# Three-layer mixer forward pass: norms and the weight tiles around them by halves of the tokens

## Chip, cores and metric

The kernel runs on one core of one Trainium2 chip. The metric is device time in microseconds (us) of that core, median of several runs.

## What is computed

A row of 256 tokens by 1024 features goes through two blocks with a mixer and a SwiGLU each, and a third block with three attention branches. The parts that matter here are the norm and what stands on both sides of it:

```python
def rms_norm(x, g):
    y = xf * lax.rsqrt(jnp.mean(xf * xf, axis=-1, keepdims=True) + EPS)
    return (y * g.astype(jnp.float32)).astype(x.dtype)

for i in range(DEPTH):                       # DEPTH = 2
    h = rms_norm(x, norm_mix[i])
    x = x + mixer_i(h, ...)                  # conv and pooling; then sparse attention and conformer
    x = x + swiglu(rms_norm(x, norm_ffn[i]), ffn_gate[i], ffn_up[i], ffn_down[i])
h = rms_norm_2(x, ln_g_2)                    # third block: three attention branches, then x + ...
```

Each norm needs the whole feature row of a token, but no other token.

## The kernel before

Tokens lie on the 128 partitions in two halves (i = 0, 1). All weights stream through as 150 tiles of 1 MB (128 x 2048 fp32). SyncE loads a tile into `raw`, ScalarE copies it to `whi` in the reduced type (`split_hi`, L374), VectorE makes the rest `wlo` (`split_lo`, L382), and TensorE forms each product of two fp32 operands from three reduced matmuls, hi·hi, hi·lo and lo·hi (`product`, L396). There are three slots (SPLIT) for `whi`/`wlo`; a slot is free when TensorE has counted the tile in `tile_used`.

There are five stages: mix0, ffn0, mix1, ffn1 and the third block (blk2). Each starts with a norm, numbered e = 0 to 4. A tile comes in two kinds. A *feature* tile (`mm_feature`, L410, and the gate and up tiles of `ffn_pe`, L579 to 589) has 128 x 128 pieces of the weight as the stationary operand and `hhi`/`hlo` of all 256 tokens as the moving one: 48 matmuls of 256 columns. A *token* tile or a *rows* tile (`mm_rows`, L423, and the tiles of blk2) has 128 tokens as the stationary operand and 512 weight columns moving: 24 matmuls of 512 columns, 12 for each half of the tokens.

Between two stages the order, written out by hand and tied by semaphores, is this. TensorE multiplies the old stage's last two rows tiles, both halves of the tokens in each, and counts `rows_done` at the end of each quarter of the last one. VectorE adds the four quarters to `x` (`add_x`, L492). ScalarE squares and sums each half (L445), GpSimd raises the sum to the power -1/2 (L462), the scaled rows `xn` come from VectorE for half 0 (L466) and from ScalarE for half 1 (L450), TensorE transposes them into PSUM (`norm_pe`, L483), and ScalarE and VectorE form `hhi` (L455) and `hlo` (L479) in eight pieces of 256 columns. Only then does the first tile of the next stage start, each of its first eight steps waiting for `h_lo` (`wait_h`, L406). The first two tiles of the new stage are split before or during the norm. For e = 1 to 3 these are feature tiles, for e = 4 token tiles; e = 0 stands at the start of the program with no stage before it.

Of the kernel before, what the change touches and what calls it, by code (L numbers as in the profile page):

```python
# [15 lines left out]
F32 = mybir.dt.float32  # L16
# [108 lines left out]
def build(nc, a, out):  # L125
    ctx = ExitStack()
    with ctx:
# [242 lines left out]
        total_tiles = N_B2 + 55  # L370

# [34 lines left out]
        def wait_h(pe, e, k, bank=0):  # L406

            pe.wait_ge(h_lo, KC * e + max(k + 1, 2 * (bank - 4) + 2))

        def mm_feature(n, bank, norm=None):  # L410
# [3 lines left out]
            for f in range(2):  # L414
                for k in range(KC):
                    c = slice(f * P, f * P + P)
                    if f == 0 and norm is not None:
                        wait_h(nc.tensor, norm, k, bank)
                    mm = product(ps[:, bank, f * T:(f + 1) * T], hi[:, k, c], lo[:, k, c],
                                 hhi[:, k, :], hlo[:, k, :], k == 0, k == KC - 1)  # L420
            mm.then_inc(tile_used, 1)

        def mm_rows(n, lhs_hi, lhs_lo, k0, first, last, bank=0):  # L423


            hi, lo = w_parts(n, 2)
            for i in range(NT):
                for h in range(2):
                    for k in range(2):
                        tok, c = slice(i * P, i * P + P), slice(h * 512, h * 512 + 512)  # L430
                        mm = product(ps[:, bank + 2 * i + h, :], lhs_hi[:, k0 + k, tok], lhs_lo[:, k0 + k, tok],
                                     hi[:, k, c], lo[:, k, c], first and k == 0, last and k == 1)
                    if last and 2 * i + h < 3:
                        mm.then_inc(rows_done, 1)
            return mm

        def norm_act(act, e, v0):
            act.wait_ge(x_landed, 16)  # L440
            act.wait_ge(eps_set, 2)
            for i in range(NT):
# [21 lines left out]
        def norm_dve(dve, e, v0):  # L464
# [10 lines left out]
            else:  # L475
                split_lo(dve, (N_FFN0, N_MIX1, N_FFN1, N_B2)[e - 1] + 1)
            for k in range(KC):
                dve.wait_ge(h_hi, KC * e + k // 2 * 2 + 2)
                nc.vector.scalar_tensor_tensor(hlo[:, k, :], ps[:, 4 + k // 2, (k % 2) * T:(k % 2 + 1) * T],  # L479
                                               vec[:, v0 + k:v0 + k + 1], hhi[:, k, :].bitcast(F32),  # L480
                                               ALU.mult, ALU.subtract).then_inc(h_lo, 1)

        def norm_pe(pe, e):  # L483
            for i in range(NT):
                pe.wait_ge((xn_ready, xn1_ready)[i], e + 1)
                for k in range(KC):
                    c = (k % 2) * T + i * P
                    mm = nc.tensor.transpose(ps[:, 4 + k // 2, c:c + P], xn[:, i, k * P:(k + 1) * P], ident[:, :])
                    if i and k % 2:
                        mm.then_inc(xn_T, 1)  # L490

        def add_x(dve, e, last_tile, bank=0):  # L492

            for j in range(4):
                i, h = j // 2, j % 2
                if j < 3:
                    dve.wait_ge(rows_done, 3 * e + j + 1)
# [3 lines left out]
                nc.vector.tensor_tensor(xs, xs, ps[:, bank + j, :], ALU.add).then_inc(x_added, 1)  # L501
# [33 lines left out]
        def ffn_act(act, l, n):  # L535
            def step(c, i):
# [7 lines left out]
                split_hi(act, g + 3 + (1 if c else 0), i)  # L544
                act.wait_ge(gu_ready, i * 2 + (FSTEPS * l + c + 1))
                nc.scalar.activation(ghi[:, c % 2, :, :], gu[:, c % 2, :, :], ACT.Copy).then_inc(gu_hi, 1)
            steps_of(act, step, lambda: split_hi(act, n + 34))

        def ffn_dve(dve, l, n):
            def step(c, i):  # L550
# [9 lines left out]
                split_lo(dve, g + 3 + (1 if c else 0), i)  # L560
# [3 lines left out]
            steps_of(dve, step, lambda: None)  # L564
            add_x(dve, 2 * l + 1, n + 3 * FSTEPS)

        def ffn_pe(pe, l, n):
            def down(c, i, first=False):
# [155 lines left out]
        def mix1_pe(pe):  # L724
            mm_feature(CONF[0][0], 0, 2)
            mm_feature(CONF[0][1], 1)
            for t in range(2):
                for half in range(2):
# [75 lines left out]
            for m in STEPS1:  # L804
# [1470 lines left out]
```

## Time and profile before

| | us |
|---|---|
| median of 3 runs | 1100.98 |
| the runs | 1100.46 to 1286.97 |
| profiled execution, its own time | 1110.08 |
| span of the profiled execution, first to last instruction | 1108.3 |
| TensorE matmul busy / weight load busy | 1030.8 / 916.6 |
| VectorE / ScalarE / GpSimd busy | 613.7 / 492.9 / 194.7 |

The profiled execution is 9.1 us (0.8%) above the median; differences are worked out inside it and then set against the median. Matmul durations overlap in the records, so what one matmul costs is read from the distance between starts.

### The profile page before, as it was taken

To read this page: it belongs to the slowest core of one execution; us is meant where nothing else is said; L and a number is where in the kernel's file an instruction comes from. 1 tells how busy PE (TensorE), PEld (TensorE's weight loads), DVE (VectorE), ACT (ScalarE), POOL (GpSimd) and SP (SyncE) were. 2 spreads that over 40 slices of the span, in tenths; PEclk is the share of its full clock that TensorE was granted. 3 is DMA by queue.
4 is the path that set the end of the run, shared out by engine and by line. 5 is a ranking of instruction groups with operands and counts; after the bars stand their busy time and mean duration, and the time that the engine had idled before them with its cause. 6 is when DMAs were issued, how large, how long until landed. Compare 5 with 4: busy or idle time off the path is not lost.

```text
span 1108.3 us, 16443 instructions
## 1 busy us (share of the span) xinstructions
PE 1030.8 (93%) x6750; PEld 916.6 (83%) x6750; DVE 613.7 (55%) x830; ACT 492.9 (44%) x688; POOL 194.7 (18%) x185
## 2 busy tenths in 40 slices
PE   5998999999898888879999998999999999699998
PEld 5987999999788677669999997777777778699996
DVE  4764554454587694345454455455655555755664
ACT  5335444344444443444344344455554545345452
POOL 0006910000122021100000000333442503400000
PEclk9998999999898795699999999999999999899999
DMA  8653565656554320034655665454435543544260
GB/s 277 197 174 115 190 190 184 194 185 192 162 183 150 114 75 2 1 113 142 195 186 175 194 212 172 147 171 134 143 123 171 159 146 107 160 154 136 93 227 39
DMA packets 120273, 168.61 MB, mean 152 GB/s; under 512 B 6356, under 2 KB 89364, under 8 KB 120212
## 3 DMA queue, kind: packets, MB, share of 16 engines
q1 hardware_dynamic: 119776, 167.58, 47.0%
q8 instruction: 42, 0.69, 0.2%
q10 hardware_dynamic: 436, 0.19, 0.1%
q14 instruction: 19, 0.16, 0.0%
HBM read 165.29 MB, written 2.46 MB: 151 GB/s over the span
## 4 chain that ended last, share of the span: by engine, by line
PE 83%; DVE 6%; ACT 5%; POOL 3%; issue 2%; DMA 1%; SPq 0%; DVEq 0%; ACTq 0%; POOLq 0%
PE ps L397 25%; PE ps L399 24%; PE ps L398 24%; PE ps L635 3%; PE ps L609 2%; PE ps L623 2%; ACT scratch_sb L673 1%; DVE scratch_sb L1097 1%; DVE wlo_sb L386 1%; POOL sinv_sb L462 1%; PE ps L785 1%; ACT whi_sb L380 1%; POOL scratch_sb L1986 1%; DMA scratch_sb<-conf_dw 1%; POOL b_inv_sb L1980 1%
## 5 line engine op out<-in xcount | busy, mean ns | idle before, releaser
L386 DVE TENSOR_TENSOR wlo_sb<-raw_sb,whi_sb 128x2048 fp32r<-128x2048 f32 x150 | 345.2, 2301 | 220.7 <-ACT whi_sb L380 220.6
L380 ACT ACTIVATE whi_sb<-raw_sb 128x2048 fp32r<-128x2048 f32 x150 | 287.0, 1914 | 201.2 <-PE ps L399 198.1
L397 PE MATMUL ps<-hhi_sb,whi_sb 128*128 128x256 f32 x1088 | 310.0, 285 | 11.0 <-DVE qkl_sb L1867 7.2
L398 PE MATMUL ps<-hlo_sb,whi_sb 128*128 128x256 f32 x1088 | 308.1, 283 | 0.0
L399 PE MATMUL ps<-hhi_sb,wlo_sb 128*128 128x256 f32 x1088 | 307.5, 283 | 0.0
L397 PEld LDWEIGHTS ps<-hhi_sb,whi_sb 128*128 128x128 f32 x1088 | 209.2, 192 | 14.8 <-DVE wlo_sb L386 7.4
L398 PEld LDWEIGHTS ps<-hlo_sb,whi_sb 128*128 128x128 f32 x1088 | 209.2, 192 | 0.8
L399 PEld LDWEIGHTS ps<-hhi_sb,wlo_sb 128*128 128x128 f32 x1088 | 209.0, 192 | 0.0
L397 PE MATMUL ps<-whi_sb,hhi_sb 128*128 128x512 f32 (+1 forms) x336 | 135.0, 402 | 1.5 <-DVE hlo_sb L479 1.4
L398 PE MATMUL ps<-wlo_sb,hhi_sb 128*128 128x512 f32 (+1 forms) x336 | 131.1, 390 | 0.0
L399 PE MATMUL ps<-whi_sb,hlo_sb 128*128 128x512 f32 (+1 forms) x336 | 131.1, 390 | 0.0
L397 PE MATMUL ps<-whi_sb,yhi_sb 128*128 128x512 f32 (+1 forms) x288 | 113.7, 395 | 7.3 <-DVE qkl_sb L1214 4.0
L398 PE MATMUL ps<-wlo_sb,yhi_sb 128*128 128x512 f32 (+1 forms) x288 | 113.2, 393 | 0.0
L399 PE MATMUL ps<-whi_sb,ylo_sb 128*128 128x512 f32 (+1 forms) x288 | 113.2, 393 | 0.0
L673 ACT ACTIVATE scratch_sb<-scratch_sb,nmax_sb 128x128 f32<-128x128 f32 (+1 forms) x112 | 50.1, 448 | 119.7 <-DVE nmax_sb L647 119.7
L462 POOL TENSOR_TENSOR sinv_sb<-ssum_sb,nhalf_sb 128x1 f32<-128x1 f32 x10 | 11.6, 1163 | 450.5 <-ACT scratch_sb L445 450.5
L647 DVE CUSTOM_DVE_ANT_0 scratch_sb<-ps,scratch_sb 128x128 f32<-128x128 f32 (+1 forms) x112 | 35.6, 354 | 80.9 <-PE ps L609 74.0
L397 PEld LDWEIGHTS ps<-whi_sb,hhi_sb 128*128 128x128 f32 x336 | 65.1, 194 | 15.3 <-issue 1.8
L399 PEld LDWEIGHTS ps<-whi_sb,hlo_sb 128*128 128x128 f32 x336 | 65.1, 194 | 13.9
L398 PEld LDWEIGHTS ps<-wlo_sb,hhi_sb 128*128 128x128 f32 x336 | 65.2, 194 | 12.1
L397 PEld LDWEIGHTS ps<-whi_sb,yhi_sb 128*128 128x128 f32 (+1 forms) x288 | 53.1, 184 | 19.8 <-DVE qkl_sb L1214 4.2
L399 PEld LDWEIGHTS ps<-whi_sb,ylo_sb 128*128 128x128 f32 (+1 forms) x288 | 53.1, 184 | 12.7
(270 smaller groups left out, 1237.1 us busy)
## 6 DMA issues: line engine op xcount, KB each, us to landing
raw_sb<-w_in SPq DMA_DIRECT2D x45, 1024.0 KB, 5.3
raw_sb<-ffn_gate SPq DMA_DIRECT2D x22, 1024.0 KB, 5.3
raw_sb<-ffn_up SPq DMA_DIRECT2D x22, 1024.0 KB, 5.2
raw_sb<-ffn_down SPq DMA_DIRECT2D x22, 1024.0 KB, 4.9
raw_sb<-w_in_odd SPq DMA_DIRECT2D x9, 1024.0 KB, 5.2
raw_sb<-w_in_even SPq DMA_DIRECT2D x8, 1024.0 KB, 7.1
raw_sb<-w_branch SPq DMA_DIRECT2D x6, 1024.0 KB, 5.1
scratch_sb<-bias_rows_dram SPq DMA_DIRECT2D x40, 128.0 KB, 2.7
```

The source lines that it names most:

```text
L380: nc.scalar.activation(whi[:, n0 % SPLIT, :], raw[:, n0 % RAW, :], ACT.Copy).then_inc(hi_ready, 1)
L386: nc.vector.tensor_tensor(wlo[:, n0 % SPLIT, :], raw[:, n0 % RAW, :], whi[:, n0 % SPLIT, :].bitcast(F32), ALU.subtract).then_inc(lo_ready, 1)
L397: nc.tensor.matmul(dst, l_hi, r_hi, start=first, stop=False)
L398: nc.tensor.matmul(dst, l_hi, r_lo, start=False, stop=False)
L399: return nc.tensor.matmul(dst, l_lo, r_hi, start=False, stop=last)
L462: nc.gpsimd.tensor_tensor(sinv[:, t], ssum[:, t], nhalf[:, 0:1], ALU.pow).then_inc(rms_inv, 1)
L609: mm = nc.tensor.matmul(ps[:, e, 0:len(v) * P], ql if part == 2 else qh, kl if part == 1 else kh, start=(part == 0), stop=(part == 2))
L623: mm = nc.tensor.transpose(ps[:, 2 + n % 2, at:at + P], pr[:, 2 * (n % 2) + e, j * P:(j + 1) * P], ident[:, :])
L635: mm = nc.tensor.matmul(ps[:, O_BANK, at:at + HD], pT[:, n % 2, e * len(v) + j, :], v[j], start=(j == 0), stop=(j == len(v) - 1))
L647: nc.vector.tensor_tensor_reduce(pr[:, 2 * (n % 2) + e, 0:w], ps[:, e, 0:w], bias, -1.0, 3e38, ALU.add, ALU.min, nmax[:, g, j:j + 1]).then ...
L673: nc.scalar.activation(row, row, ACT.Exp, scale=-1.0, bias=nmax[:, g, j:j + 1], accum_out=psum_[:, g, j:j + 1]).then_inc(p_ready, 1)
L785: mm = nc.tensor.matmul(ps[:, 5, at:at + T], onesd[:, :], src[:, c, :], start=(c == 0), stop=(c == CC - 1))
```

## The change

All five norms go by halves. `x` of half 0 is added, squared, scaled and transposed while TensorE still multiplies half 1 of the old stage, and the new stage's first two tiles are multiplied for half 0 while half 1 goes through its norm. The last two tiles of a stage run as A half 0, B half 0, A half 1, B half 1 (`last_half`); the transposes of half 0 stand before the last quarter of B, those of half 1 after the first new tile's half 0. The new stage's first two tiles run in the order first tile half 0, second half 0, first half 1, second half 1. For a feature tile that means 96 matmuls of 128 columns where there were 48 of 256 (`first_tile`); a token tile keeps its shape (`first_tokens`). `hhi` and `hlo` are made in sixteen pieces of 128 columns. e = 0 uses the same `first_tiles`. The split of the new stage's second tile moves behind the first square on ScalarE. In mix1 two banks change, and two waits (`th_ready`, `z_ready`) come earlier.

```diff
+        def first_tile(pe, e, n, bank, i, late):
+            hi, lo = w_parts(n, KC)
+            tok, at = slice(i * P, i * P + P), KC * (NT * e + i)
+            pe.wait_ge(hi_ready, n + 1)
+            if not late:
+                pe.wait_ge(lo_ready, n + 1)
+            for f in range(2):
+                c, dst = slice(f * P, f * P + P), ps[:, bank, f * T + i * P:f * T + i * P + P]
+                for k in range(KC):
+                    pe.wait_ge(h_hi, at + k + 1)
+                    nc.tensor.matmul(dst, hi[:, k, c], hhi[:, k, tok], start=(i + f + k == 0), stop=False)
+                    if late:
+                        pe.wait_ge(h_lo, at + k + 1)
+                        nc.tensor.matmul(dst, hi[:, k, c], hlo[:, k, tok], start=False, stop=False)
+                    else:
+                        nc.tensor.matmul(dst, lo[:, k, c], hhi[:, k, tok], start=False, stop=False)
...
+        def first_tiles(pe, e, n, banks):
+            first_tile(pe, e, n, banks[0], 0, False)
+            if e:
+                norm_pe(pe, e, 1)
+            first_tile(pe, e, n + 1, banks[1], 0, True)
+            first_tile(pe, e, n, banks[0], 1, False)
+            first_tile(pe, e, n + 1, banks[1], 1, True)
...
+        def last_half(pe, e, n, lhs_hi, lhs_lo, k0, next_hi, next_lo, next_k0, bank=0):
+            for h in range(2):
+                mm = rows_part(n, lhs_hi, lhs_lo, k0, 1, h, False, False, bank)
+            mm.then_inc(tile_used, 1)
+            rows_part(n + 1, next_hi, next_lo, next_k0, 1, 0, False, True, bank)
+            norm_pe(pe, e, 0)
+            rows_part(n + 1, next_hi, next_lo, next_k0, 1, 1, False, True, bank).then_inc(tile_used, 1)
...
+            square(0)
+            if e:
+                split_hi(act, STAGES[e] + 1)
+                lead(0)
+                square(1)
+                scale()
...
+            lead(1)
...
-                split_lo(dve, (N_FFN0, N_MIX1, N_FFN1, N_B2)[e - 1] + 1)
+                add_x(dve, e - 1, 1, STAGES[e], 2 if e == 1 else 0)
...
+            rest(0)
+            if e:
+                split_lo(dve, STAGES[e] + 1)
+            rest(1)
...
         def mix1_pe(pe):
-            mm_feature(CONF[0][0], 0, 2)
-            mm_feature(CONF[0][1], 1)
+            first_tiles(pe, 2, CONF[0][0], (6, 7))
             for t in range(2):
+                if t == 1:
+                    pe.wait_ge(th_ready, 1)
+                    pe.wait_ge(z_ready, 2)
...
+            if not order:
+
+                body[1], body[2] = body[2], body[1]
...
-            for t in range(8):
-                mm_feature(N_MIX0 + t, t, 0 if t == 0 else None)
+            first_tiles(pe, 0, N_MIX0, (0, 1))
+            for t in range(1, 8):
+                if t >= 2:
+                    mm_feature(N_MIX0 + t, t)
```

TensorE's queue between mix0 and ffn0 (e = 1), before: the last matmul of the last rows tile, the two sets of eight transposes, and the first ffn0 gate tile.

```order
L399 MATMUL ps<-whi_sb,ylo_sb 128x512
L488 MATMUL ps<-ident_sb,scratch_sb 128x128 [waits xn_ready,x_added]
L488 MATMUL ps<-ident_sb,scratch_sb 128x128 x7
L488 MATMUL ps<-ident_sb,scratch_sb 128x128 [waits xn1_ready]
L488 MATMUL ps<-ident_sb,scratch_sb 128x128 x7
L397 MATMUL ps<-hhi_sb,whi_sb 128x256 [waits h_lo,lo_ready]
```

And after, around the transposes of half 1 (`xn1_ready`), which stand between the first tile's half 0 and the second tile's half 0:

```order
L445 MATMUL ps<-hlo_sb,whi_sb 128x128 [waits h_lo,lo_ready]
L445 MATMUL ps<-hlo_sb,whi_sb 128x128 [waits h_lo] x15
L561 MATMUL ps<-ident_sb,scratch_sb 128x128 [waits x_added,xn1_ready]
L561 MATMUL ps<-ident_sb,scratch_sb 128x128 x7
L431 MATMUL ps<-hhi_sb,whi_sb 128x128 [waits h_hi,hi_ready]
L434 MATMUL ps<-hlo_sb,whi_sb 128x128 [waits h_lo]
```

The matmuls of the new stage's first tiles went from 256 to 128 moving columns (the second number of 128x128), and 48 of them now stand between the two sets of transposes.

VectorE's queue at the same place, before: two splits of weights, the four additions to `x`, the scaled row, one split, the eight pieces of `hlo`.

```order
L386 TENSOR_TENSOR wlo_sb<-raw_sb,whi_sb 128x2048 [waits hi_ready] x2
L501 TENSOR_TENSOR x_sb<-x_sb,ps 128x512 [waits rows_done] x3
L501 TENSOR_TENSOR x_sb<-x_sb,ps 128x512 [waits tile_used]
L466 TENSOR_SCALAR scratch_sb<-x_sb,sinv_sb 128x1024 [waits rms_inv]
L386 TENSOR_TENSOR wlo_sb<-raw_sb,whi_sb 128x2048 [waits hi_ready]
L479 SCALAR_TENSOR_TENSOR hlo_sb<-ps,vec_sb,hhi_sb 128x256 [waits h_hi] x8
```

And after:

```order
L387 TENSOR_TENSOR wlo_sb<-raw_sb,whi_sb 128x2048 [waits hi_ready] x2
L574 TENSOR_TENSOR x_sb<-x_sb,ps 128x512 [waits rows_done] x2
L530 TENSOR_SCALAR scratch_sb<-x_sb,sinv_sb 128x1024 [waits rms_inv]
L574 TENSOR_TENSOR x_sb<-x_sb,ps 128x512 [waits rows_done]
L574 TENSOR_TENSOR x_sb<-x_sb,ps 128x512 [waits tile_used]
L545 SCALAR_TENSOR_TENSOR hlo_sb<-ps,vec_sb,hhi_sb 128x128 [waits h_hi] x8
L387 TENSOR_TENSOR wlo_sb<-raw_sb,whi_sb 128x2048 [waits hi_ready]
L545 SCALAR_TENSOR_TENSOR hlo_sb<-ps,vec_sb,hhi_sb 128x128 [waits h_hi] x8
```

The scaled row of half 0 now stands ahead of the additions of half 1, and the split of the new stage's second tile stands between the two halves of `hlo`.

TensorE's queue between ffn1 and blk2 (e = 4), after; before, both sets of transposes stood together here as in the first fence, and the next matmuls were L397 of 128x512.

```order
L1668 MATMUL ps<-wlo_sb,hhi_sb 128x512 [waits lo_ready]
L1675 MATMUL ps<-whi_sb,hlo_sb 128x512 [waits h_lo] x4
L561 MATMUL ps<-ident_sb,scratch_sb 128x128 [waits x_added,xn1_ready]
L561 MATMUL ps<-ident_sb,scratch_sb 128x128 x7
L1665 MATMUL ps<-whi_sb,hhi_sb 128x512 [waits h_hi,hi_ready]
```

Here only twelve matmuls of 512 columns stand between the transposes of half 0 and those of half 1, and no matmul became narrower.

## Rows read from the trace of the kernel before

**Rows 1.** The page: engines, and two groups (line engine op, busy, mean ns | idle before).

```profile
PE 1030.8 (93%) x6750; PEld 916.6 (83%) x6750; DVE 613.7 (55%) x830; ACT 492.9 (44%) x688; POOL 194.7 (18%) x185
...
L386 DVE TENSOR_TENSOR wlo_sb<-raw_sb,whi_sb 128x2048 fp32r<-128x2048 f32 x150 | 345.2, 2301 | 220.7 <-ACT whi_sb L380 220.6
L380 ACT ACTIVATE whi_sb<-raw_sb 128x2048 fp32r<-128x2048 f32 x150 | 287.0, 1914 | 201.2 <-PE ps L399 198.1
```

**Rows 2.** Timeline of TensorE, mix0 to ffn0 (start us, duration us, instruction, idle before).

```profile
89.50 0.40 PE L398 MATMUL ps<-wlo_sb,yhi_sb 128*128 128x512 f32 x1
89.73 0.40 PE L399 MATMUL ps<-whi_sb,ylo_sb 128*128 128x512 f32 x1
...
91.67 1.06 PE L488 MATMUL ps<-ident_sb,scratch_sb 128*128 128x128 f32 x8 [1.54 <-DVE scratch_sb L466]
...
97.99 0.55 PE L397 MATMUL ps<-hhi_sb,whi_sb 128*128 128x256 f32 x1 [0.65 <-DVE hlo_sb L479]
...
111.92 0.28 PE L397 MATMUL ps<-hhi_sb,whi_sb 128*128 128x256 f32 x1
```

**Rows 3.** Busy time by stretch (stretch, length, PE, PEld, DVE, ACT, POOL, PEclk, DMA).

```profile
98.00:104.00 6.00, 6.00 (x29) 6.00 (x30) 4.50 (x7) 4.21 (x6) 6.00 (x8) 0.51 0.00 1
```

**Rows 4.** Timeline of TensorE: old stage's last matmul, first one behind both new tiles.

```profile
285.29 0.40 PE L399 MATMUL ps<-whi_sb,ylo_sb 128*128 128x512 f32 x1
...
306.69 0.40 PE L397 MATMUL ps<-whi_sb,hhi_sb 128*128 128x512 f32 x1
...
490.52 0.40 PE L399 MATMUL ps<-whi_sb,ylo_sb 128*128 128x512 f32 x1
...
512.00 0.28 PE L397 MATMUL ps<-hhi_sb,whi_sb 128*128 128x256 f32 x1
...
685.36 0.40 PE L399 MATMUL ps<-whi_sb,ylo_sb 128*128 128x512 f32 x1
...
707.19 0.40 PE L397 MATMUL ps<-whi_sb,hhi_sb 128*128 128x512 f32 x1
```

**Rows 5.** Timeline of TensorE: 74 starts apart at 256 columns; 12 apart at 24.

```profile
20.07 0.28 PE L397 MATMUL ps<-hhi_sb,whi_sb 128*128 128x256 f32 x1
...
28.70 0.27 PE L399 MATMUL ps<-hhi_sb,wlo_sb 128*128 128x256 f32 x1
...
329.34 0.26 PE L397 MATMUL ps<-gwhi_sb,hhi_sb 128*128 128x24 f32 x1
...
330.68 0.26 PE L397 MATMUL ps<-gwhi_sb,hhi_sb 128*128 128x24 f32 x1
```

**Rows 6.** Timeline of TensorE: the start of the program.

```profile
12.84 3.62 PE L488 MATMUL ps<-ident_sb,scratch_sb 128*128 128x128 f32 x16
16.73 0.55 PE L397 MATMUL ps<-hhi_sb,whi_sb 128*128 128x256 f32 x1 [0.26 <-DVE hlo_sb L479]
```

**Rows 7.** Timelines of VectorE, ScalarE and GpSimd in the norm between ffn0 and mix1.

```profile
285.73 0.69 DVE L501 TENSOR_TENSOR x_sb<-x_sb,ps 128x512 f32<-128x512 f32 x1 [0.71 <-PE ps L399]
286.33 0.75 DVE L466 TENSOR_SCALAR scratch_sb<-x_sb,sinv_sb 128x1024 f32<-128x1024 f32 x1
...
292.27 3.23 DVE L479 SCALAR_TENSOR_TENSOR hlo_sb<-ps,vec_sb,hhi_sb 128x256 fp32r<-128x256 f32 x8 [3.00 <-ACT hhi_sb L455]
...
286.45 1.06 ACT L445 ACTIVATE scratch_sb<-x_sb 128x1025 f32<-128x1025 f32 x1 [1.57 <-DVE x_sb L501]
...
291.40 3.03 ACT L455 ACTIVATE hhi_sb<-ps,vec_sb 128x256 fp32r<-128x256 f32 x8 [0.53 <-PE ps L488]
...
284.96 0.57 POOL L462 TENSOR_TENSOR sinv_sb<-ssum_sb,nhalf_sb 128x1 f32<-128x1 f32 x1 [143.49 <-ACT scratch_sb L445]
287.68 2.01 POOL L462 TENSOR_TENSOR sinv_sb<-ssum_sb,nhalf_sb 128x1 f32<-128x1 f32 x1 [2.15 <-ACT scratch_sb L445]
```

**Rows 8.** Timeline of TensorE: the wait ahead of mix1's last two tiles.

```profile
479.45 0.50 PE L397 MATMUL ps<-whi_sb,yhi_sb 128*128 128x512 f32 x1 [1.41 <-DVE ylo_sb L1289]
```

**Rows 9.** Busy time by stretch, mix1 (columns as in rows 3).

```profile
332.80:336.10 3.30, 3.30 (x18) 3.30 (x17) 3.29 (x6) 0.00 (x0) 1.14 (x2) 0.52 0.81 284
412.00:448.00 36.00, 31.78 (x146) 26.41 (x146) 16.86 (x52) 11.72 (x33) 3.30 (x3) 0.50 0.09 30
```

More of the change, by code:

```diff
@@ L421, in mm_feature @@
             mm.then_inc(tile_used, 1)
+        def first_tile(pe, e, n, bank, i, late):
[14 more added lines that the diff above has]
+                        nc.tensor.matmul(dst, lo[:, k, c], hhi[:, k, tok], start=False, stop=False)
+            pe.wait_ge(lo_ready, n + 1)
+            for f in range(2):
+                c, dst = slice(f * P, f * P + P), ps[:, bank, f * T + i * P:f * T + i * P + P]
+                for k in range(KC):
+                    pe.wait_ge(h_lo, at + k + 1)
+                    if late:
+                        mm = nc.tensor.matmul(dst, lo[:, k, c], hhi[:, k, tok], start=False, stop=(i + f == 2 and k == KC - 1))
+                    else:
+                        mm = nc.tensor.matmul(dst, hi[:, k, c], hlo[:, k, tok], start=False, stop=(i + f == 2 and k == KC - 1))
+            if i == NT - 1:
+                mm.then_inc(tile_used, 1)
@@ new lines, in first_tiles, with rows_part @@
+        def first_tiles(pe, e, n, banks):
[5 more added lines that the diff above has]
+            first_tile(pe, e, n + 1, banks[1], 1, True)
+        def rows_part(n, lhs_hi, lhs_lo, k0, i, h, first, last, bank=0):
+            hi, lo = w_parts(n, 2)
+            tok, c = slice(i * P, i * P + P), slice(h * 512, h * 512 + 512)
+            for k in range(2):
+                mm = product(ps[:, (bank + 2 * i) % 4 + h, :], lhs_hi[:, k0 + k, tok], lhs_lo[:, k0 + k, tok],
+                             hi[:, k, c], lo[:, k, c], first and k == 0, last and k == 1)
+            if last and 2 * i + h < 3:
+                mm.then_inc(rows_done, 1)
+            return mm
@@ L423, in mm_rows @@
         def mm_rows(n, lhs_hi, lhs_lo, k0, first, last, bank=0):
-            hi, lo = w_parts(n, 2)
             for i in range(NT):
                 for h in range(2):
[L429 to L434, printed above, removed]
@@ L441, in norm_act, with square @@
             act.wait_ge(eps_set, 2)
-            for i in range(NT):
+            def square(i):
                 if e:
@@ L475, in norm_dve @@
             else:
-                split_lo(dve, (N_FFN0, N_MIX1, N_FFN1, N_B2)[e - 1] + 1)
-            for k in range(KC):
[L478 to L497, printed above, removed]
+                add_x(dve, e - 1, 1, STAGES[e], 2 if e == 1 else 0)
+            def rest(i):
+                for k in range(KC):
+                    dve.wait_ge(h_hi, KC * (NT * e + i) + k // 4 * 4 + 4)
+                    nc.vector.scalar_tensor_tensor(hlo[:, k, i * P:(i + 1) * P],
+                                                   ps[:, NORM_BANK[e][i] + k // 4, k % 4 * P:(k % 4 + 1) * P],
+                                                   vec[:, v0 + k:v0 + k + 1],
+                                                   hhi[:, k, i * P:(i + 1) * P].bitcast(F32),
+                                                   ALU.mult, ALU.subtract).then_inc(h_lo, 1)
@@ L498, in add_x @@
+        def add_x(dve, e, i, last_tile, bank=0):
+            for h in range(2):
+                if 2 * i + h < 3:
+                    dve.wait_ge(rows_done, 3 * e + 2 * i + h + 1)
                 else:
@@ L589, in step, with tail @@
                     mm.then_inc(tile_used, 1)
-                if c:
+                if c and c < FSTEPS - 1:
                     down(c - 1, i, c == 1)
-            steps_of(pe, step, lambda: down(FSTEPS - 1, 0))
+            def tail():
+                t, c = d_tile(n, FSTEPS - 2), FSTEPS - 2
+                parts = [(ghi[:, k % 2, :, :], glo[:, k % 2, :, :]) for k in (c, c + 1)]
+                for k in range(2):
+                    pe.wait_ge(lo_ready, t + k + 1)
+                    pe.wait_ge(gu_lo, FSTEPS * l + c + k + 1)
+                    for h in range(2):
+                        rows_part(t + k, *parts[k], 0, 0, h, False, k == 1)
+                last_half(pe, 2 * l + 2, t, *parts[0], 0, *parts[1], 0)
+            steps_of(pe, step, tail)
         O_BANK = 4
@@ L898, in mix1_pe @@
                     out_rows(1, 6, False, False)
+            pe.wait_ge(oT_lo, 1)
+            for j in range(2):
+                pe.wait_ge(lo_ready, OUT1 + 3 + j)
+                for h in range(2):
+                    rows_part(OUT1 + 2 + j, yhi, ylo, 2 * j, 0, h, False, j == 1)
             pe.wait_ge(oT_lo, 2)
-            out_rows(2, 0, False, False)
-            out_rows(3, 2, False, True)
+            last_half(pe, 3, OUT1 + 2, yhi, ylo, 0, yhi, ylo, 2)
         def flat_part(y, kv):
@@ L2092, in _ @@
                 nc.scalar.activation(yhi[:, j, :], yb[:, j, :], ACT.Copy).then_inc(y_hi, 1)
-            for t in range(11, 14):
+            for t in range(11, 13):
                 split_hi(act, N_MIX0 + t)
@@ L2233, in _ @@
             mm.then_inc(pool_mm, 1)
-            for j in range(4):
+            for j in range(2):
                 pe.wait_ge(lo_ready, N_MIX0 + 8 + j + 1)
-                pe.wait_ge(y_lo, (2 * j + 2) if j < 2 else (8 if j == 3 else 6))
+                pe.wait_ge(y_lo, 2 * j + 2)
                 if j == 0:
```

140 lines of the change are left out of this document (91 added, 49 removed).

## Prediction

> **What bounds the kernel.** I read the page first: TensorE is busy 93% of the span, VectorE 55% [rows 1], so the time is TensorE's queue plus its idle stretches. Then TensorE's timeline at a stage border: after mix0's last matmul (89.73) the first ffn0 matmul starts at 97.99 [rows 2], so 8 us hold nothing but sixteen transposes. Then the stretch behind it: from 98 to 104 the granted clock is 0.51, the 1.2 GHz level [rows 3], because the engine had idled before. The reader should see that a border costs twice, in the gap and in slow matmuls behind it.
>
> From the end of the old stage's last matmul to the first matmul behind the new stage's first two tiles, a border takes (last start + 0.23, the distance of two 512-column starts in rows 2): e = 1: 111.92 - 89.96 = 22.0; e = 2: 306.69 - 285.52 = 21.2; e = 3: 512.00 - 490.75 = 21.2; e = 4: 707.19 - 685.59 = 21.6 [rows 2, 4].
>
> **What a half-width matmul costs.** This decides the change. A 256-column matmul starts every 8.63 / 74 = 0.117 us; a matmul of 24 columns still every 1.34 / 12 = 0.112 us [rows 5]. So below 256 columns the start distance hardly falls: the load of 128 stationary columns sets it, once per matmul, since the page counts as many loads as matmuls (x6750 each) [rows 1]. Eight fp32 transposes of 128 columns in 1.06 us say about the same [rows 2]. The trace has no reduced-type matmul of 128 columns on the full array; its bounds are 0.117 from above and half of it, 0.058, from below. I take 0.111, next to the 24-column row, which loads the same kind of weights. A half tile is then 48 x 0.111 = 5.3 us, nearly what a whole one cost (48 x 0.117 = 5.6). Two feature tiles go from 11.2 to 192 x 0.111 = 21.3 us: **10.1 us more** at each of e = 0, 1, 2, 3. At e = 4 the tiles are token tiles and pay nothing. The Trainium skill (TensorE: Matmul & The Clock Gate, Back-to-back issue gap) gives about 81 ns for a sustained stream of loads and matmuls at 128 columns. By it the sum below would be lower by 4 x 192 x 0.030 = 23 us, an estimate of 1083; no row here gets under 0.111, so I do not use it.
>
> **What the halves hide.** I count from the end of B half 0 (t = 0). A half 0 plus B half 0 are 24 matmuls of 512 columns, 5.6 us, as are A and B half 1. TensorE: A half 1 to 2.8, first quarter of B half 1 to 4.2. Meanwhile the second addition of half 0 ends at 0.9 (0.69), square 1.23 (286.45 to the power's start at 287.68), power 0.57, scaled row 0.75 [rows 7], and some 0.05 for each hand-over: ready at 3.7. The transposes run without a wait, 4.2 to 5.1, and B ends at 6.5. ScalarE splits the second new tile from 3.0 to 4.9 (1.91 [rows 1]), then makes `hhi`. Its 128-column pieces are not in the trace; bounds are half and all of the 256-column piece (3.03 / 8 = 0.38, and for `hlo` 3.23 / 8 = 0.40 [rows 7]); I take 0.27, a fixed part and half of the rest. `hhi` is done at 7.1, well ahead of its readers; `hlo`, behind the additions of half 1 (done 7.4), at 9.6, while its first piece is wanted at 10.1. First tile half 0: 6.5 to 11.8. Half 1: x at 7.4, square to 8.7, power to 9.3 beside `hlo`, scaled row on ScalarE (about 1.1, as the square's pass over the same row took 1.06 [rows 7]) to 10.5; wanted at 11.8, so it is hidden with 1.3 to spare. If the power takes 2.01, as the second power did [rows 7], it is just late by 0.1. If the pieces cost all of 0.38, half 1 is ready at 11.0, still hidden. Transposes to 12.7, then three more half tiles: end at **28.7**. The old border in the same count is 5.6 longer than above.
>
> - e = 1: 28.7 - 5.6 = 23.1 against 22.0: **+1.1**.
> - e = 2: VectorE splits the next stage's first tile (2.29 [rows 1]) ahead of the additions and delays them by 0.7; the transposes wait 0.25. 23.35 against 21.2: **+2.2**.
> - e = 3: before, TensorE waited 1.41 for `ylo` of half 1 ahead of the last two tiles [rows 8]. A and B half 0 need half 0 alone, so that wait goes, 1.6 with the empty pipeline ahead of it: 23.1 - 1.6 against 21.2: **+0.3**.
> - e = 4: delayed as e = 2, B ends at 6.8; twelve matmuls of 512 columns (2.8) end at 9.6. Then the transposes of half 1 wait until about 10.9, the one wait that stays. With them (0.9) and three parts of 2.8 the end is 20.1. 20.1 - 5.6 = 14.5 against 21.6: **-7.1**. Late next is the third tile's split, which stands behind the last `hlo` on ScalarE; I see it ready 0.2 us ahead, and 1 us late at worst.
> - e = 0: nothing lies ahead to hide under. The sixteen transposes end at 16.3; the old start waited to 16.73 and both tiles ended at 28.8 [rows 5, 6]. Now 16.3 + 21.3 + 0.4 (a few matmuls at the low level) = 38.0: **+9.1**.
>
> Sum: +1.1 + 2.2 + 0.3 - 7.1 + 9.1 = **+5.6 us**. The slow matmuls after the gaps are inside the old borders and gone from the new ones, so three borders gain some 8 us of gap and 2 to 3 of clock and pay 10.1 for it. In the profiled execution that is 1108.3 to 1113.9 of span; on the median it is 0.5%: 1100.98 + 5.5 = 1106.5. Everything after a border depends on TensorE's position, so I pass the shifts on in full. The earlier waits for `th_ready` and `z_ready` cost nothing: they stand 11 us of matmuls behind the tiles they need. Two unknowns of about 2 us a border (power or pieces late at e = 4, 0.109 or 0.117 for the matmul, +-1.2 a border at four borders) give this case 1100 to 1113.
>
> **Rivals.**
>
> *The start stays at the low clock (slower).* The program begins on an idle engine: sixteen transposes start 0.213 apart (3.62 us) [rows 6], the distance of the 1.2 GHz level; 256-column matmuls came behind them, and by 20.07 the starts were at 0.117, the 2.4 GHz level [rows 5]. Now 128-column matmuls stand there, and at the low level a load of 128 columns takes the same 0.213, so the array moves columns half of the time. Against it: nothing forces the level to wait for that. For it: in mix1 the level stayed at 0.50 for 36 us although TensorE counted 31.8 of them as busy, with small matmuls, and after a run of 24-column matmuls without a gap it fell to 0.52 [rows 9]. If it stays, the first tiles end at 16.3 + 192 x 0.213 = 57.2, and the next full-width tile loses 1.8 until the level rises: 59.0 instead of 38.0, +21.0. Time 1127.5. The level could differ between executions.
>
> *The half-width matmul is cheap (faster).* If the load hid under its neighbours and 128 columns cost 0.058, two feature tiles would cost 11.1, as before, and 10.2 at each of four borders would go: 5.6 - 40.7 = -35, time 1066. From 0.075 down it is faster by 2% (27.6 / 768 = 0.036 under 0.111). Rows 5 speak against it: 24 columns did not get under 0.112. The page's figure named above would be this mechanism in part.
>
> *The low clock takes the borders too.* If the 128-column runs drop the level as the 24-column run did [rows 9], three borders lose 192 x (0.213 - 0.111) = 19.6 each and the start 21: +86, time 1186. Against it: rows 9's run moved a fifth as many columns.
>
> *The cover is too short.* If the power takes 2.01 for half 0 too, the transposes wait 1 us at four borders: +4, 1110.5. That stays inside the range.
>
> **How the numbers follow.** Forecast 0.50 with its wait variant 0.06; the start at the low clock 0.30; cheap matmul 0.08; low clock everywhere 0.06. 1097 to 1132 leaves out the last two and the edges; the likeliest case alone is 1100 to 1113. A measurement of this kernel can tell about 2% from no change, 22 us: faster 0.08 is the cheap matmul; slower is the start (0.30) plus the low clock everywhere (0.06); the rest, 0.56, is the forecast.
>
> **What would show it.** Right: starts 0.11 apart in the 128-column tiles, 192 of them at each of e = 0 to 3; no gap over 1 us at e = 1 to 3, one of about 1.3 ahead of the second transposes at e = 4; clock 1.00 at all borders; the first token tile of mix1 behind two tiles some 2 us later than before, relative to ffn0's end; two tiles of blk2 7 us earlier. Wrong: 0.213 through the first 40 us (the second case), 0.06 to 0.08 apart (the third), or gaps of 2 us and more at the borders.

## The result, and the profile after the change

The changed kernel takes 1114.59 us (median of 20 executions) against 1104.61 for the kernel before (20 executions on the same chip). The ratio is 1.0079, 95% interval 1.0058 to 1.0101: 8.7 us (6.4 to 11.2) slower, inside the 2% that count as no change. Another comparison later gave 1.0102 (1.0070 to 1.0134). The ratio leaves out three of the twenty executions, which took 1135.3 to 1137.3, and one of before at 1286.97. The forecast was 1106.5, with a range of 1097 to 1132.

The profiled execution took 1115.1 (span 1113.3). The engines from the page of the profile, and from the trace's groups the two that answer to [rows 1], with the new pieces of `hhi` and one group of the half-width matmuls (line engine op, busy, mean ns | idle before):

```profile
PE 1056.6 (95%) x7134; PEld 946.6 (85%) x7134; DVE 619.1 (56%) x870; ACT 498.9 (45%) x728; POOL 192.4 (17%) x185
...
L387 DVE TENSOR_TENSOR wlo_sb<-raw_sb,whi_sb 128x2048 fp32r<-128x2048 f32 x150 | 345.7, 2305 | 227.4 <-ACT whi_sb L381 227.2
L381 ACT ACTIVATE whi_sb<-raw_sb 128x2048 fp32r<-128x2048 f32 x150 | 287.0, 1915 | 177.5 <-PE ps L400 172.5 <-PE ps L443 3.0 <-DVE hlo_sb L545 1.7
L431 PE MATMUL ps<-hhi_sb,whi_sb 128*128 128x128 f32 x256 | 58.5, 276 | 0.0
L501 ACT ACTIVATE hhi_sb<-ps,vec_sb 128x128 fp32r<-128x128 f32 x80 | 21.5, 386 | 7.9 <-PE ps L561 7.9
```

TensorE is busier (95% for 93%) and later done: 384 more matmuls, 96 for each pair of feature tiles. Its timeline at mix0 to ffn0, which answers to [rows 2]: the last matmul ahead of the two old tiles, both sets of transposes, the first half-width matmuls, and the first full-width one behind the two new tiles.

```profile
87.53 0.40 PE L400 MATMUL ps<-whi_sb,ylo_sb 128*128 128x512 f32 x1
...
97.33 0.39 PE L400 MATMUL ps<-whi_sb,ylo_sb 128*128 128x512 f32 x1
97.56 1.04 PE L561 MATMUL ps<-ident_sb,scratch_sb 128*128 128x128 f32 x8
98.36 0.48 PE L398 MATMUL ps<-whi_sb,yhi_sb 128*128 128x512 f32 x1
...
100.01 0.27 PE L431 MATMUL ps<-hhi_sb,whi_sb 128*128 128x128 f32 x1
100.12 0.28 PE L436 MATMUL ps<-hhi_sb,wlo_sb 128*128 128x128 f32 x1
...
105.15 1.06 PE L561 MATMUL ps<-ident_sb,scratch_sb 128*128 128x128 f32 x8
105.97 0.31 PE L431 MATMUL ps<-hhi_sb,whi_sb 128*128 128x128 f32 x1
...
122.08 0.34 PE L398 MATMUL ps<-hhi_sb,whi_sb 128*128 128x256 f32 x1
```

Neither set of transposes has an idle stretch in brackets at its line's end. The gap of 8 us is gone, and so is the low clock behind it: the stretches at the borders e = 1 to 4 (stretch, length, PE, PEld, DVE, ACT, POOL, PEclk, DMA) stand at 1.00, where [rows 3] had 0.51 at e = 1.

```profile
99.80:122.00 22.20, 22.20 (x201) 22.16 (x199) 9.45 (x19) 10.55 (x18) 20.01 (x29) 1.00 0.30 96
296.60:318.80 22.20, 22.20 (x201) 22.19 (x200) 12.50 (x21) 9.48 (x18) 4.83 (x5) 1.00 0.52 149
502.00:524.20 22.20, 22.20 (x201) 22.15 (x200) 9.41 (x19) 9.29 (x17) 0.56 (x1) 1.00 0.29 95
686.00:712.00 26.00, 25.03 (x120) 20.30 (x120) 16.12 (x29) 15.88 (x26) 1.10 (x2) 1.00 0.37 122
```

In the first three nothing waits, and 22.2 us pass, with 0.8 for the second transposes, where two tiles at full width need 11.2. In the fourth 0.97 are idle, ahead of the second transposes (702.77); the first matmul behind both tiles starts at 712.10:

```profile
700.70 1.09 PE L1675 MATMUL ps<-whi_sb,hlo_sb 128*128 128x512 f32 x4
702.77 1.10 PE L561 MATMUL ps<-ident_sb,scratch_sb 128*128 128x128 f32 x8 [0.97 <-ACT scratch_sb L507]
...
712.10 0.40 PE L398 MATMUL ps<-whi_sb,hhi_sb 128*128 128x512 f32 x1
```

The start of the program, answering to [rows 5, 6]: six matmuls 0.213 apart, then 0.112, and the 192 end at 37.8 (the next transpose starts at 37.91; it was 28.91).

```profile
16.66 0.41 PE L431 MATMUL ps<-hhi_sb,whi_sb 128*128 128x128 f32 x1
16.88 0.33 PE L436 MATMUL ps<-hhi_sb,wlo_sb 128*128 128x128 f32 x1
17.05 0.27 PE L431 MATMUL ps<-hhi_sb,whi_sb 128*128 128x128 f32 x1
17.16 0.28 PE L436 MATMUL ps<-hhi_sb,wlo_sb 128*128 128x128 f32 x1
...
37.91 0.21 PE L2340 MATMUL ps<-ident_sb,scratch_sb 40*32 40x40 f32 x1
```

One table for the rest. A border here runs from the start of the last matmul ahead of the two old tiles to the first matmul behind the two new ones (87.53 to 122.08 above), read the same way in every timeline; "start" is when the transpose begins that stands at 37.91 above. The second and third columns of before and the second of after come from later runs of the same two kernels (below).

| us | before, three profiles | after, two profiles | forecast | first profiles |
|---|---|---|---|---|
| start (e = 0) | 28.91, 28.13, 28.62 | 37.91, 37.47 | +9.1 | +9.0 |
| e = 1 | 33.39, 32.10, 32.37 | 34.54, 34.54 | +1.1 | +1.15 |
| e = 2 | 32.47, 31.98, 32.05 | 34.43, 34.43 | +2.2 | +1.96 |
| e = 3 | 34.23, 33.94, 34.05 | 34.41, 34.42 | +0.3 | +0.18 |
| e = 4 | 32.91, 32.68, 32.73 | 25.46, 26.07 | -7.1 | -7.45 |
| sum | 161.9, 158.8, 159.8 | 166.75, 166.9 | +5.6 | +4.84 |

### The profile page after: what moved, and what is told of

It reads as the page before. It is cut to its first block, busy times and chain, and to the rows that moved or that the text cites. A ratio compares the mean times of both kernels' runs of the same rounds, so it can differ in the third digit from the quotient of the medians.

```text
span 1113.3 us, 17330 instructions
## 1 busy us (share of the span) xinstructions
PE 1056.6 (95%) x7134; PEld 946.6 (85%) x7134; DVE 619.1 (56%) x870; ACT 498.9 (45%) x728; POOL 192.4 (17%) x185
## 4 chain that ended last, share of the span: by engine, by line
PE 86%; DVE 5%; ACT 4%; POOL 2%; issue 2%; DMA 0%; SPq 0%; DVEq 0%; ACTq 0%
PE ps L398 23%; PE ps L399 22%; PE ps L400 22%; PE ps L431 3%; PE ps L719 3%; PE ps L693 2%; PE ps L707 2%; PE ps L436 1%; PE ps L445 1%; PE ps L443 1%; PE ps L434 1%; ACT scratch_sb L757 1%; DVE wlo_sb L387 1%; DVE scratch_sb L1184 1%; PE ps L561 1%
## 5 line engine op out<-in xcount | busy, mean ns | idle before, releaser
L398 PE MATMUL ps<-hhi_sb,whi_sb 128*128 128x256 f32 x960 | 269.9, 281 | 8.8 <-DVE qkl_sb L1982 7.2
L399 PE MATMUL ps<-hlo_sb,whi_sb 128*128 128x256 f32 x960 | 268.6, 280 | 0.0
L400 PE MATMUL ps<-hhi_sb,wlo_sb 128*128 128x256 f32 x960 | 268.5, 280 | 0.0
L398 PEld LDWEIGHTS ps<-hhi_sb,whi_sb 128*128 128x128 f32 x960 | 181.2, 189 | 11.1 <-DVE wlo_sb L387 7.4
L399 PEld LDWEIGHTS ps<-hlo_sb,whi_sb 128*128 128x128 f32 x960 | 181.2, 189 | 0.8
L400 PEld LDWEIGHTS ps<-hhi_sb,wlo_sb 128*128 128x128 f32 x960 | 181.1, 189 | 0.0
L398 PE MATMUL ps<-whi_sb,hhi_sb 128*128 128x512 f32 (+1 forms) x320 | 127.9, 400 | 0.0
L400 PE MATMUL ps<-whi_sb,hlo_sb 128*128 128x512 f32 (+1 forms) x320 | 124.3, 389 | 0.0
L399 PE MATMUL ps<-wlo_sb,hhi_sb 128*128 128x512 f32 (+1 forms) x320 | 124.2, 388 | 0.0
L526 POOL TENSOR_TENSOR sinv_sb<-ssum_sb,nhalf_sb 128x1 f32<-128x1 f32 x10 | 5.8, 578 | 464.4 <-ACT scratch_sb L493 464.4
```

Source lines behind the costliest of these rows:

```text
L398: nc.tensor.matmul(dst, l_hi, r_hi, start=first, stop=False)
L399: nc.tensor.matmul(dst, l_hi, r_lo, start=False, stop=False)
L400: return nc.tensor.matmul(dst, l_lo, r_hi, start=False, stop=last)
```

## Experiments

Edits are against the changed kernel. Spacings and borders come from TensorE's timeline of each run.

**Full width at the start.** `first_full` is the old 96 matmuls of 256 columns, waiting for both halves.

```diff
+            if e == 0:
+                first_full(pe, e, n, banks[0])
+                first_full(pe, e, n + 1, banks[1])
+                return
```

> The changed kernel, but at e = 0 both first tiles keep 256 columns (96 matmuls instead of 192). Theory (a half-width matmul costs a whole weight load, 0.112 us): both tiles end near 28.8 instead of 37.8, so 9.0 less than the changed kernel, about 1105.6 on its median of 1114.6; and if the executions at 1135 were ones whose start stayed at the 1.2 GHz level, none is left here. Rival (the start waits for weights anyway, or the lost time is given back later): 1112 to 1115, and executions near 1135 stay.

Measured: 1104.63 (12 executions, 1099.1 to 1108.0), ratio to before 1.0005 (0.999 to 1.002), so 0.7% (some 8 us) under the changed kernel; the start ends at 28.44, the borders stay at 34.53, 34.43, 34.41 and 25.46. So the start costs its 9 us, little or nothing of it is given back later, and without half-width matmuls there the change is a draw. No execution lies near 1135.

**Half the columns again.** The first tiles of e = 1 to 3 move 64 columns; half of their products is left out.

```diff
+            wide = P // 2 if e else P
-            tok, at = slice(i * P, i * P + P), KC * (NT * e + i)
+            tok, at = slice(i * P, i * P + wide), KC * (NT * e + i)
```

> The changed kernel, but the first tiles of e = 1 to 3 move 64 of each half's 128 columns; half of their products is left out. Theory (the load of 128 stationary columns sets the distance of starts): still 0.112 us apart, 21.3 us for 192, time as the changed kernel, 1114 +-2. Rival (moving columns set the distance): 0.06 apart, 192 x 3 x 0.054 = 31 us less, about 1083.

Measured: 1186.86. The spacing is 0.112 still, over the first 48 at each border; columns don't set it. But neither theory had what follows: behind the second transposes the clock falls, and the other 144 go 0.213 apart. Busy time by stretch (the first 48 at e = 1; the rest, at e = 1, 2 and 3; columns as above):

```profile
121.80:127.10 5.30, 5.30 (x49) 5.26 (x48) 5.00 (x10) 2.92 (x6) 3.09 (x3) 1.00 0.00 0
128.20:158.80 30.60, 30.60 (x146) 30.60 (x144) 4.45 (x9) 7.27 (x11) 30.60 (x50) 0.50 0.20 68
342.50:373.10 30.60, 30.60 (x146) 30.60 (x144) 7.01 (x11) 6.20 (x11) 0.00 (x0) 0.50 0.51 157
561.50:592.00 30.50, 30.50 (x146) 30.50 (x144) 4.45 (x9) 6.08 (x11) 0.00 (x0) 0.50 0.20 69
```

The three borders take 49.4, 50.5 and 49.1, that is 14.8, 16.1 and 14.7 more than in the changed kernel. By luck this execution also shows the second case of the prediction, in a stretch that the edit doesn't touch: the start. In TensorE's timeline, its first 128-column matmuls, what follows the 192 of them, and where the spacing changes:

```profile
16.67 0.41 PE L437 MATMUL ps<-hhi_sb,wlo_sb 128*128 128x128 f32 x1
16.88 0.41 PE L432 MATMUL ps<-hhi_sb,whi_sb 128*128 128x128 f32 x1
17.10 0.41 PE L437 MATMUL ps<-hhi_sb,wlo_sb 128*128 128x128 f32 x1
...
57.55 0.25 PE L2341 MATMUL ps<-ident_sb,scratch_sb 40*32 40x40 f32 x1
...
62.58 0.41 PE L399 MATMUL ps<-hlo_sb,whi_sb 128*128 128x256 f32 x1
62.80 0.34 PE L400 MATMUL ps<-hhi_sb,wlo_sb 128*128 128x256 f32 x1
62.97 0.28 PE L398 MATMUL ps<-hhi_sb,whi_sb 128*128 128x256 f32 x1
63.09 0.28 PE L399 MATMUL ps<-hlo_sb,whi_sb 128*128 128x256 f32 x1
...
119.59 0.38 PE L562 MATMUL ps<-ident_sb,scratch_sb 128*128 128x128 f32 x2
```

All 192 start 0.213 apart (the prediction had them end at 57.2), and the spacing falls to 0.117 only behind 256-column matmuls, at 62.9. The first transposes of e = 1 start at 119.59 instead of 97.56: 22.0 later, where the prediction had 21.0. The granted clock does not say so here:

```profile
16.40:57.30 40.90, 40.90 (x194) 40.90 (x192) 10.84 (x20) 8.07 (x13) 0.00 (x0) 1.00 0.39 125
```

The column shows 1.00, as the trace's first record of the clock is the rise at 62.9. That the level is the low one is read from the spacing: 0.213 is the spacing where the column does show 0.50, of 64-column matmuls in the rows above and of 128-column ones in the next experiment.

**The start behind an idle stretch**, at half and at full width (one line, in the changed kernel and in the first experiment):

```diff
         def first_tiles(pe, e, n, banks):
+            if e == 0:
+                pe.wait_ge(lo_ready, 2)
```

> The changed kernel, but the first tiles of e = 0 also wait for the second tile's split, so that TensorE idles some 6 us between the transposes and its 128-column matmuls (first one near 22). Theory (at the 1.2 GHz level a run of 128-column matmuls does not bring the clock back): starts 0.213 apart for all 192, end near 22 + 40.9 = 63, clock at 1.00 only behind them; time 1114.6 + 6 + 20 = 1141. Rival (any unbroken run of matmuls brings it back): 0.112 apart after a few us, end near 45, time 1121.

> As e0_full (256 columns at e = 0), with the same added wait of some 6 us. Theory (the wider matmuls bring the clock back soon): clock 1.00 within some 6 us of the first one, both tiles end near 22 + 11.2 + 2 = 35, time 1104.6 + 6 = 1111 (3 executions out of 20 as at 1135 would not be seen). Rival (the idle stretch alone decides, whatever the width): 0.213 apart throughout, end near 43, 1119.

Measured: 1141.88 (1141.5, 1142.3) and 1109.46 (8 executions). At half width the next transpose starts at 63.20, at full width at 35.50. Busy time by stretch, the 128-column run first (half-width kernel), then the first 18 of the 256-column matmuls and the rest (full-width kernel):

```profile
22.00:63.00 41.00, 40.92 (x192) 40.96 (x192) 4.67 (x4) 2.40 (x2) 0.00 (x0) 0.50 0.26 81
```

```profile
22.30:26.20 3.90, 3.81 (x18) 3.85 (x19) 2.39 (x3) 0.00 (x0) 0.00 (x0) 0.50 0.80 229
26.20:35.50 9.30, 9.30 (x81) 9.17 (x80) 2.29 (x1) 2.40 (x2) 0.00 (x0) 1.00 0.44 141
```

TensorE is busy throughout in the first row and stays at 0.50, the 1.2 GHz level; the clock rises at 67.6, behind 256-column matmuls. In the full-width kernel it rises at 26.2, during the first tile. So the width decides here: behind the same idle stretch the 128-column run stays low to its end and the 256-column run does not. A low start is not always kept, though. In the changed kernel's first profile the level rose at 17.0, six 128-column matmuls into the run; in its second the run is 0.11 apart from the start (15.91). Whether the level rises by then differs between executions, and what decides it is not shown.

**How much cover is worth.** Full width at e = 0 in all three. At e = 1 to 3: no cover; a quarter (128 of the first tile's 256 features by halves); the whole first tile by halves.

No cover:

```diff
-            first_tile(pe, e, n, banks[0], 0, False)
...
+            norm_pe(pe, e, 1)
+            first_full(pe, e, n, banks[0])
+            first_full(pe, e, n + 1, banks[1])
```

A quarter (`first_f0` is `first_tile` for f = 0 alone):

```diff
-            first_tile(pe, e, n, banks[0], 0, False)
...
+            first_f0(pe, e, n, banks[0], 0)
+            norm_pe(pe, e, 1)
+            first_f0(pe, e, n, banks[0], 1)
+            first_full(pe, e, n, banks[0], (1,), False)
+            first_full(pe, e, n + 1, banks[1])
```

One tile:

```diff
             first_tile(pe, e, n, banks[0], 0, False)
             norm_pe(pe, e, 1)
-            first_tile(pe, e, n + 1, banks[1], 0, True)
             first_tile(pe, e, n, banks[0], 1, False)
-            first_tile(pe, e, n + 1, banks[1], 1, True)
+            first_full(pe, e, n + 1, banks[1])
```

> Full width at e = 0; at e = 1 to 3 nothing stands between the old stage and the second transposes, and both new tiles run at full width behind them. Theory (half width costs more than the idle time it fills): an idle stretch of 4 to 5 us ahead of the second transposes, then 11.2 us instead of 21.5; each border 5.6 shorter than in the changed kernel, less 3.4 if the granted clock falls to 0.5 for one stretch of 6.8 us. So 1089 to 1099, and the clock record says which. Rival (the half-width matmuls earn their cost, as they cover the norm): no faster than e0_full, 1106 or more.

> Full width at e = 0; at e = 1 to 3 only the first 128 of the first tile's 256 features are multiplied by halves (24 matmuls on each side of the second transposes), the rest at full width. Theory: 2.7 us of half-width work, an idle stretch of some 1.3 that leaves the clock at 1.00, transposes, 2.7, 2.8 and 5.6: borders 5.9 shorter than in the changed kernel, 1105.6 - 17.7 = 1088. If even that idle stretch costs the clock: 3.4 more at each, 1098. Rival (half-width work is cheap where it covers the norm): 1106 or more.

> The version of quarter once more, for a narrower interval and a second profile. Expected: borders 28.9, 28.9, 28.8 and 25.5 as in its first profile, start at full width, ratio to the kernel before 0.983 to 0.990, no execution 20 us above the rest.

> As quarter, but the whole first tile of e = 1 to 3 goes by halves (48 matmuls of 128 columns on each side of the second transposes), the second tile at full width. Theory (a pair of half-width matmuls costs 0.107 more than one of full width, and the cover is worth no more than the idle time it fills): 24 more pairs cost 2.6, the 0.9 of idle time and the 0.3 to 0.4 behind it go, border 30.3 to 30.7 instead of 28.9, so 4 to 5 us in all above quarter, 1093 to 1094. Rival (more cover is better): border under 28.9.

| | borders e = 1, 2, 3 | time | ratio to before (95%) |
|---|---|---|---|
| changed kernel | 34.54, 34.43, 34.41 | 1114.59 | 1.0079 (1.0058 to 1.0101) |
| one tile | 30.01, 29.90, 29.88 | 1092.14 | 0.9882 (0.9846 to 0.9918) |
| a quarter | 28.94, 28.90, 28.84 | 1089.10 | 0.9871 (0.9849 to 0.9892) |
| a quarter, again | 28.95, 28.83, 28.83 | 1089.41 | 0.9852 (0.9821 to 0.9883) |
| no cover | 31.22, 29.95, 31.00 | 1091.57 | 0.9886 (0.9865 to 0.9906) |

TensorE's timeline ahead of the second transposes at e = 1, without cover:

```profile
91.86 0.40 PE L400 MATMUL ps<-whi_sb,ylo_sb 128*128 128x512 f32 x1
96.03 1.97 PE L579 MATMUL ps<-ident_sb,scratch_sb 128*128 128x128 f32 x8 [3.77 <-ACT scratch_sb L525]
```

The same place with a quarter:

```profile
94.60 1.09 PE L594 MATMUL ps<-ident_sb,scratch_sb 128*128 128x128 f32 x8 [0.60 <-ACT scratch_sb L540]
95.81 0.30 PE L473 MATMUL ps<-hhi_sb,whi_sb 128*128 128x128 f32 x1
```

And the clock there, busy time by stretch, without cover, behind the idle time:

```profile
95.40:102.20 6.80, 6.17 (x29) 6.11 (x30) 5.07 (x10) 5.58 (x11) 6.80 (x8) 0.50 0.49 154
```

With a quarter, over the whole border:

```profile
88.00:107.00 19.00, 18.29 (x143) 17.22 (x142) 10.27 (x20) 13.21 (x24) 14.19 (x19) 1.00 0.35 112
```

The three are close, and all are faster than both kernels, by less than the 2% that count as a change but with intervals that leave out 1. Without cover 3.8 us are idle and the clock is at 0.50 for 6.8 behind (for 3.4 at e = 2, whose border is 1.2 shorter); with one tile 48 pairs are narrow and nothing is slow; a quarter leaves 0.6 idle and the clock at 1.00. From a quarter to one tile the border grows by 1.05, where 1.4 to 1.8 were expected. A pair costs 2 x 0.112 - 0.117 = 0.107 more than one full matmul: the changed kernel pays that 96 times at a border, 10.3 us, a quarter 24 times, 2.6, and keeps the clock. By the borders it is the best version; the intervals of the three ratios overlap. It lies 1.3 to 1.5% under the kernel before.

**No cover at e = 4.** Second transposes right behind the old stage, the four half tiles after them.

```diff
+            norm_pe(pe, 4, 1)
             for e in order:
                 if e[0] == "weights" and e[2] < N_B2 + 2:
                     first_tokens(pe, e[2], e[4], bank(e[1][3] + e[4]))
-                    if (e[2], e[4]) == (N_B2, 0):
-                        norm_pe(pe, 4, 1)
```

> The changed kernel, but at e = 4 the second transposes stand right behind the old stage; no token tile is multiplied between the two sets, the four half tiles follow. Theory (the twelve 512-column matmuls there are free cover): second transposes at the same time, 6.2 us behind the first; then four parts of 2.8 instead of three, +2.8; the idle stretch of some 4 us lowers the clock as it did in all_full, +1.7 to +3.4. Border 28.1 to 31.5 instead of 25.35. Rival (the chain of half 1 waits for TensorE, so the transposes come earlier too): border under 27.

Measured: 1119.2 (one execution), border 29.75 in the table's count and 29.64 in that of the expectation, against 25.46 and 25.35: 4.3 more, in the range. The second transposes come 6.20 behind the first, against 6.22 in the changed kernel. TensorE's timeline, the old stage's last matmul and these transposes:

```profile
697.23 0.40 PE L400 MATMUL ps<-whi_sb,ylo_sb 128*128 128x512 f32 x1
701.40 1.97 PE L561 MATMUL ps<-ident_sb,scratch_sb 128*128 128x128 f32 x8 [3.77 <-ACT scratch_sb L507]
```

At token tiles the 2.8 us of cover are won outright; the other 1.5 us lie behind the idle stretch.

**The two kernels once more**, unedited, for other executions' profiles.

> The kernel before itself, another execution with its profile. The medians say that the change costs 8 to 10 us, the two profiles only 5.0. Theory (the profiled execution of before, 1110, had longer low stretches of the clock than most, so its borders or mix1 were read too long): an execution near 1103 shows the same 0.5 stretches shorter or fewer, by some 10 us in all. Rival (the missing 4 us are in work that the profile does not show): the same stretches, the difference outside the span.

> The changed kernel once more, with another profile. By the two profiles of before, mix1 (from behind e = 2's tiles to the last matmul ahead of ffn1's border) takes 171.1 us in one execution and 160.6 in the other, by the 0.5 stretches of the clock. Theory (the 4 us that the medians show beyond the +4.9 of the borders are mix1's): borders at 34.5, 34.4, 34.4 and 25.5 again, start again 9 us later, and mix1 at 166 or more in most executions, time 1109 to 1116; some 3 in 20 near 1136 with the start at the low level. Rival (the 4 us are chance): median within 1107 to 1110.

> The kernel before once more, with another profile and the clock of each execution. Theory: borders at 32 to 33.4 and 32 to 32.9 as in its other two profiles, mix1 anywhere between 160 and 171, executions from 1096 to 1111 with the median near 1103. Rival (its executions differ elsewhere): mix1 the same in all three profiles.

Measured, in this order: 1096.43 (one), 1115.77 (6 executions, 1110.4 to 1119.3, none near 1136) and 1104.79 (12 executions, 1102.2 to 1108.0). Borders and start are in the table above. What differs most between executions is the middle of mix1, from its twelve transposes to the last matmul ahead of ffn1's border, which the change leaves alone. Busy time by stretch, the first profile of before:

```profile
355.20:477.80 122.60, 100.95 (x623) 85.30 (x622) 74.22 (x189) 52.51 (x123) 15.52 (x23) 0.74 0.16 53
```

The second profile of before:

```profile
351.40:465.00 113.60, 92.06 (x623) 78.57 (x621) 74.12 (x189) 52.32 (x123) 16.31 (x23) 0.82 0.18 57
```

The first profile of after:

```profile
367.50:489.90 122.40, 100.76 (x623) 85.24 (x622) 74.12 (x189) 52.48 (x123) 15.42 (x23) 0.74 0.16 53
```

The third profile of before has 118.8 at 0.77, the second of after 122.8 at 0.74. The same 623 matmuls take 113.6 us at a mean clock of 0.82 and 122.6 at 0.74. The prediction stands on the longest of the three profiles of before.

## Why the prediction was right, and where its size was off

- *A half-width matmul costs a load.* Right: 0.112 measured, 0.111 taken, and 64 columns cost the same. The third case (cheap matmuls) is out. The 81 ns of the Trainium skill (TensorE: Matmul & The Clock Gate, Back-to-back issue gap) were not met either: in no run of 128-column matmuls here is the usual spacing under 0.112.
- *What the halves hide.* Right: no wait at e = 1 to 3. The pieces of `hhi` took 0.27 (21.5 us for 80), the number taken between 0.19 and 0.38. The ten powers took 0.55 to 0.80 and none 2.01 [rows 7], so the cover was not too short.
- *The borders one by one.* Each within 0.4 of its forecast, the sum +4.84 for +5.6. The wait left at e = 4 was foretold at 1.3 between starts and measured at 0.97 idle, 1.14 by the starts (702.77 less 701.40 and 0.23 for the matmul before it). In the second profile the third tile came late as well, with 0.46 idle for its split, where the forecast had it 0.2 ahead and 1 late at worst; hence 26.07.
- *The clock at the borders* stayed at 1.00, as the forecast had it. The rival with the low clock at all of them did not come at 128 columns. It came at 64, for 144 of the 192 matmuls: 14.7 to 16.1 us a border, where the rival had 19.6 for all of them. That fits what the prediction held against it, that [rows 9] moved a fifth as many columns, but rests on one execution.
- *The start at the low clock*, the case with 0.30, exists but is not the usual one. It was shown in two profiles, 0.213 through all 192: in one it came by itself (22.0 us against 21.0 forecast), in the other behind an added wait. The executions at 1135 to 1137 lie 21 to 23 above the median, which fits. So does their mean granted clock: 0.965 to 0.968, as in the others (0.963 to 0.972), where 41 us at 0.50 on record would have taken some 0.018 off; a low start ahead of the first record would not. And none of the 31 executions of the five runs with a full-width start and no added wait lies 20 us above the rest. But none of the three was profiled: that they are this case is inferred.
- *The time on the median* was the step that was off: 1106.5 forecast, 1114.6 measured. Of the 8.1 us, 3.6 are the base (three runs with a median of 1100.98, twenty with 1104.61). The other 4.5 are between +5.5 forecast and the 10.0 between the medians (8.7 by the ratio). The term that was mis-sized is the old borders (22.0, 21.2, 21.2, 21.6) and the old start: they were read in one execution at the upper end. Over three profiles the start and the borders of before sum to 160.2 and not 161.9, so that the change costs 6.7 there and not 4.84. The rest, 2.0 of 8.7, is within the interval of 6.4 to 11.2. It could be mix1: over the eleven profiles that have the changed mix1, those of the edited versions among them, it takes 166.0 to 171.3 us from behind e = 2's tiles to the last matmul ahead of ffn1's border, with a mean of 168.6; the three of before have 160.6, 167.4 and 171.1, with a mean of 166.4. That is the right size, but it hangs on the one profile at 160.6, so it stays open.

## What to carry to other kernels

Splitting work by tokens to hide a chain cost no extra matmul where the tokens are the stationary operand (e = 4: 7 us won) and a weight load per added matmul where they are the moving one: from 24 to 256 columns, count matmuls, not columns. Then narrow only as many matmuls as the idle time needs: 24 pairs left 0.6 us idle here, and 96 paid 10.3 us to leave none. And where a difference of 1% matters, read the terms of before from more than one profiled execution, since one and the same stretch differed by 9 us of clock.

## What the hardware showed that was not expected

- TensorE was busy without a gap at either level. In the changed kernel 192 matmuls of 128 columns passed at 1.00 at each of three borders (22.20 of 22.20 us busy); in the late start 192 of them passed at 0.50 (40.92 of 41.00), while 256-column matmuls in their place saw it rise during the first tile; and with 64 columns the clock fell at all three borders and stayed at 0.50 (30.60 of 30.60).
- GpSimd was slower beside VectorE's weight split. GpSimd's timeline at e = 1 in the version with a quarter:

```profile
92.81 0.55 POOL L559 TENSOR_TENSOR sinv_sb<-ssum_sb,nhalf_sb 128x1 f32<-128x1 f32 x1 [5.83 <-ACT scratch_sb L526]
93.36 0.61 POOL L2201 TENSOR_SCALAR qkh_sb<-ident_sb,dwh_sb 128x128 fp32r<-128x128 f32 x1
93.95 2.39 POOL L2203 TENSOR_SCALAR qkl_sb<-ident_sb,dwl_sb 128x128 fp32r<-128x128 f32 x1
...
96.90 0.60 POOL L2203 TENSOR_SCALAR qkl_sb<-ident_sb,dwl_sb 128x128 fp32r<-128x128 f32 x1
```

VectorE's timeline at the same place, and in the kernel before ahead of mix1:

```profile
93.54 2.33 DVE L387 TENSOR_TENSOR wlo_sb<-raw_sb,whi_sb 128x2048 fp32r<-128x2048 f32 x1
```

```profile
286.99 2.28 DVE L386 TENSOR_TENSOR wlo_sb<-raw_sb,whi_sb 128x2048 fp32r<-128x2048 f32 x1
```

  The instruction that starts inside the split (93.54 to 95.87) takes 2.39 instead of 0.60 and ends behind it. Before the change the second power stood inside the split (from 287.68) and took 2.01 [rows 7], and so at all four borders (2.01 to 2.02); after it the power stands beside `hlo`, which reads PSUM, and takes 0.55 to 0.57 at all four. So the new order on VectorE also took some 1.5 us out of the chain of half 1.
